# Head of a one-core decoder layer: x loaded first, the first modulation chunk in two halves of 256 columns, bias rows copied by VectorE

## Chip, cores, metric

The kernel runs on one core of a Trainium2 chip. The metric is device time in microseconds (us), the median of the runs; smaller is better.

## The reference, cut to what matters

One decoder layer on x of 256 tokens by 2048 columns: a SwiGLU feed-forward block, token mixing (eight MLA heads and eight NSA heads), a second SwiGLU block and a last RMSNorm. Each block's input is an RMSNorm of x, scaled and shifted by columns of a modulation vector `mod`, which is a product of one row, silu(c), with a 2048 by 18432 matrix. What the change touches is the head: `mod`'s first columns, the norm of x, the first panels of the first feed-forward block, and a table of relative position biases that is needed much later.

```python
mod = jax.nn.silu(c) @ w_ada[l] + b_ada[l]
sh1, sc1, g1, sh2, sc2, g2, sh3, sc3, g3 = jnp.split(mod, 9, axis=-1)
h = modulate(rms_norm(x, norm_ffn1[l]), sh1, sc1)
x = x + 0.5 * g1[:, None, :] * swiglu(h, w1_gate[l], w1_up[l], w1_down[l])
```

## The kernel before

All of x stays in SBUF (two tiles of 128 tokens). Weights stream in panels of 256 rows by 512 columns (512 KB) through a ring of four buffers, `raw`. ScalarE rounds a panel to `w_hi` (`hi`), VectorE subtracts to get the rest, `w_lo` (`lo`), and TensorE does twelve 128x512 matmuls for a panel (three products for each of two k tiles and two token tiles). The activations are kept the same way, as `hT_hi` and `hT_lo`.

**The start.** The first eight chunks of `mod` (512 columns each; a chunk is 4 MB of `w_ada`) come as sixteen halves of eight k tiles (2 MB), through a ring of three buffers `ada_half`. `start_half` multiplies a half with silu(c), as 16 matmul instructions of 32 output rows, summed in four groups of partitions. `add_start` adds the bias row `b_row`, `turn_start` turns the 512 columns with four transposes, `sum_start` sums the groups into `mod_cols`, and `first_scale` makes the scale columns of four k tiles of x. With them `first_tmp` (VectorE), `first_hi` (ScalarE) and `first_low` (VectorE) make one round, that is two k tiles of `hT_hi` and `hT_lo`, out of x that TensorE has transposed (`turn_norm`). One chunk serves two rounds and four panels (`first_panel(i, 0..3)`). The loop over i = 0..7 does: transpose x for round 2i+1, panel 0, panel 1, the two halves of the next chunk, panel 2, turn the next chunk, transpose x, panel 3.

**Ahead of the loop.** TensorE turns the small vectors (`v_rows`), multiplies half 0, makes nine rows of position biases (`bias_rows`: two instructions a row, with 33 rows of the array in use, 384 columns), multiplies half 1, spreads the norm's factors over the partitions (`spread_rstd`), and turns chunk 0. ScalarE copies the nine bias rows out of PSUM and squares x in between. VectorE makes the norm's factors (`norm_x`) and goes through chunk 0.

**The order of loads.** The SP queue issues half 0, half 1, panels 0 to 3, halves 2 and 3, panels 4 to 7, halves 4 and 5, and so on, in this order: a load that waits holds up those behind it. A panel's load waits until `lo` of the panel four before it is done; half i from 3 on waits until half i-3 is multiplied. The ScalarE queue issues the identity, six vectors, the one-hot bucket table, two position tables (`pe_sb`), the bias table `rel_sb`, and last x in one transfer of 2 MB. TensorE's first instruction waits for all ten constants. GpSimd spreads `rel_sb` to `rel_rep` once it has landed, and TensorE's bias rows wait for that.

Of the kernel before, what the change touches and what calls it, by code (L numbers as in the profile page):

```python
# [59 lines left out]
START_STEPS = 9  # L60
HALF = KD // 2
# [84 lines left out]
def count_chunks():  # L146
# [14 lines left out]
    for (stage, u), chunks in of.items():  # L161
        for q, a in chunks:
            if stage in ("start", "dn0", "win", "mid") or (stage == "late" and u > 0):
                before[q] = (uses[a], last[a], None if last[a] is None else steps[last[a]] + 1)
# [97 lines left out]
def decoder_layer(nc, x, c, w_ada, b_ada, norm_ffn1, w1_gate, w1_up, w1_down, norm_mix, w_in,  # L262
# [21 lines left out]
    with ExitStack() as ctx:  # L284
# [127 lines left out]
        def win_copied(c_end):  # L412
# [14 lines left out]
        const_landed, x_landed, rel_landed = sem("const_landed"), sem("x_landed"), sem("rel_landed")  # L427
        rel_set, rel_rep_set = sem("rel_set"), sem("rel_rep_set")
        ones_set, rows_set = sem("ones_set"), sem("rows_set")
# [15 lines left out]
                                 "k_turned", "kT_copied", "kT64_copied", "v_turned_c", "pe_turned", "cmp_read",  # L445
                                 "kpe_done", "cw_used", "hid_done", "hid_turned", "hidT_copied",
                                 "kc_mm", "kc_copied", "vc_copied", "gates_exp",
                                 "cmp_taken", "cmp_ready", "cmp_exped",
                                 "cmp_turned", "cmp_copied", "cmp_pv", "cmp_o", "cmp_w_landed",
                                 "rope_landed", "pads_set", "cmp_pads_set", "pick_set")}  # L450
# [37 lines left out]
        half_used = sem("half_used")  # L488
        half_landed = [sem(f"half_landed{s}") for s in range(HALF_RING)]
# [59 lines left out]
        def _(sp):  # L549
# [86 lines left out]
            def load_half(i):  # L636
# [105 lines left out]
        def _(pool):  # L742
            pool.memset(b_row[:, :, :], 0.0).then_inc(rows_set, 1)
            pool.memset(silu_pad[:, :, :], 0.0).then_inc(rows_set, 1)
            pool.memset(ones[:, :], 1.0).then_inc(ones_set, 1)
            pool.wait_ge(rel_landed, 16)
            pool.wait_ge(rel_set, 2)
            pool.tensor_copy(rel_rep[:, :, :], rel_sb[:, :].unsqueeze(2).broadcast_to([BUCKETS + 1, HEADS + 1, P]))\
                .then_inc(rel_rep_set, 1)
# [36 lines left out]
            pool.wait_ge(A["pads_set"], 4)  # L786
# [21 lines left out]
        def _(pe):  # L808
# [33 lines left out]
            def start_half(i):  # L842
# [13 lines left out]
                mm.then_inc(half_used, 1)  # L856

# [179 lines left out]
            pe.wait_ge(const_landed, 16 * 10)  # L1037
# [5 lines left out]
            def first_panel(i, e):  # L1043
# [7 lines left out]
                panel(Unit("gu0", u), j, (hT_hi, hT_lo), j // 2 * 2, 2 * (j % 2), j < 2, j >= KD - 2)  # L1051
# [9 lines left out]
            start_half(0)  # L1061
            pe.wait_ge(rel_rep_set, 1)
            bias_rows(0, HEADS + 1)
            start_half(1)
            pe.wait_ge(ones_set, 1)
            spread_rstd("ffn1", T_BANK)
            turn_start(0)
            pe.wait_ge(rstd_b_done, 1)
            turn_norm("ffn1", 0, x_tile)
            for i in range(START_CHUNKS):  # L1070
# [5 lines left out]
                first_panel(i, 1)  # L1076
# [54 lines left out]
            def beside_win(p, j):  # L1131
# [5 lines left out]
                if (p, j) == (3, 2):  # L1137
                    pe.wait_ge(gat["row_done"], 2)
                    pe.transpose(ps[:, MISC_BANK, 0:32], pe_sb[:, 0:P], id32)
                    pe.transpose(ps[0:ROPE, MISC_BANK, 32:64], pe_sb[:, P:DK], id32)  # L1140
                    pe.transpose(ps[:, MISC_BANK, 64:96], pe_sb[:, DK:DK + VD], id32).then_inc(A["pe_turned"], 1)
# [16 lines left out]
            def compress(m):  # L1158

                (which, l0), slot = cmp_part(m), m % CMP_RING  # L1160
                if m == 0:
                    pe.wait_ge(A["cmp_pads_set"], 3)
# [10 lines left out]
            def turn_cmp_values():  # L1173
# [6 lines left out]
                mm.then_inc(A["v_turned_c"], 1)  # L1180
# [65 lines left out]
            def turn_rope_keys():  # L1246
# [5 lines left out]
                pe.wait_ge(A["pads_set"], 4)  # L1252
# [58 lines left out]
            pe.wait_ge(A["vc_copied"], 2 * HPG)  # L1311
# [137 lines left out]
        def _(act):  # L1449
# [217 lines left out]
            def copy_bias_rows(first, last):  # L1667

                for h in range(first, last):
                    act.wait_ge(rev_mm, h + 1)  # L1670
                    act.activation(rev_b[:, h, :], ps[:, bias_bank(h), 0:384], ACT.Copy, scale=1.0 / SCALE).then_inc(rev_done, 1)

            act.wait_ge(ones_set, 1)
# [11 lines left out]
            copy_bias_rows(4, 6)  # L1685
            copy_rstd("ffn1", T_BANK)
            copy_bias_rows(6, 8)
            first_hi(0)
            start_hi(0, 1)
            copy_bias_rows(8, HEADS + 1)  # L1690
# [180 lines left out]
        def _(dve):  # L1871
# [266 lines left out]

            norm_x("ffn1")
# [189 lines left out]
            def copy_positions():  # L2329
                dve.wait_ge(A["pe_turned"], 1)  # L2330
# [28 lines left out]
            for p in range(1, STAGES["win"][0]):  # L2359
                U = Unit("win", p)  # L2360
                for j in range(8):
# [14 lines left out]
                    if (p, j) == (4, 5):  # L2376
                        dve.wait_ge(A["v_turned_c"], 1)
# [22 lines left out]
            def copy_values():  # L2400
                dve.wait_ge(A["kc_mm"], 2)
                for g in range(GROUPS):
                    for h in range(HPG):
                        rows, cols = slice(32 * h, 32 * h + N_CMP), slice(h * VD, (h + 1) * VD)
                        dve.tensor_copy(v_cmp[rows, g, cols], ps[rows, 6 + g, cols]).then_inc(A["vc_copied"], 1)
# [228 lines left out]
```

## Time and profile before

| | us |
|---|---|
| median of 3 runs | 2054.48 (2054.35 to 2056.19) |
| span of the profiled execution, first to last instruction | 2052.7 |
| median less that span | 1.8 |
| TensorE busy | 2019.7 (98% of the span) |
| first panel's first matmul starts at | 32.52 |

The profile is read from the head outward: which engine holds the chain in the first 40 us, at which granted clock TensorE works there, and how near the DMA engines and VectorE are to being the bound in the periods of about 16.3 us that follow.

### The profile page before, as it was taken

What the parts mean: (1) busy time and instruction counts of PE and PEld (TensorE: products, weight loads), DVE (VectorE), ACT (ScalarE), POOL (GpSimd) and SP (SyncE); (2) the same over time, 40 slices, a digit from 0 to 9 for tenths busy, and PEclk for the clock granted to TensorE, in tenths of its full rate; (3) what the DMA queues carried; (4) which work ended last, traced back from release to release, by engine and by line L of the source; (5) the groups of instructions that cost most, each with busy time, mean ns of one, the idle gap of its engine ahead of it and who ended that gap; (6) DMA issues with size and microseconds to landing.
All of it is one profiled execution on the core that took longest, in us unless ns stands there. A gap on an engine that the chain in (4) does not pass through costs nothing.

```text
span 2052.7 us, 26825 instructions
## 1 busy us (share of the span) xinstructions
PE 2019.7 (98%) x9299; PEld 1602.7 (78%) x9299; DVE 1393.5 (68%) x1852; ACT 876.4 (43%) x1127; POOL 36.6 (2%) x56
## 2 busy tenths in 40 slices
PE   7999999999999999999999999999999999999998
PEld 4668888788888888787787878788888888888886
DVE  3557878877778888996556669777774455445454
ACT  4334344344443333543445644544444444434343
POOL 0000000000000000000005000000000000000000
PEclk8999999999999999999999999999999999999999
DMA  9988988899899889798966148599986677676654
GB/s 359 386 314 308 355 318 297 282 299 279 275 320 327 309 308 343 234 367 282 295 195 240 42 147 303 165 281 291 294 249 195 193 206 203 194 217 199 199 185 134
DMA packets 341269, 533.10 MB, mean 260 GB/s; under 512 B 80825, under 2 KB 95252, under 8 KB 340280
## 3 DMA queue, kind: packets, MB, share of 16 engines
q1 hardware_dynamic: 340280, 527.81, 77.8%
q10 hardware_dynamic: 896, 4.06, 0.5%
q8 instruction: 57, 0.93, 0.2%
q14 instruction: 36, 0.29, 0.0%
HBM read 520.04 MB, written 3.89 MB: 255 GB/s over the span
## 4 chain that ended last, share of the span: by engine, by line
PE 94%; DVE 2%; issue 1%; ACT 1%; DMA 1%; ACTq 0%; SPq 0%
PE ps L810 29%; PE ps L812 29%; PE ps L811 29%; PE ps L854 2%; PE ps L839 1%; PE ps L872 1%; DVE ada_acc L1903 1%; PE ps L1333 1%; PE ps L1336 1%; PE ps L1363 1%; DVE w_lo L1885 1%; PE ps L1168 0%; PE ps L1058 0%; ACT w_hi L1457 0%; DMA raw<-in_w_uq_dram 0%
## 5 line engine op out<-in xcount | busy, mean ns | idle before, releaser
L1457 ACT ACTIVATE w_hi<-raw 128x1024 fp32r<-128x1024 f32 (+1 forms) x657 | 689.1, 1054 | 931.5 <-PE ps L812 554.7
L1885 DVE TENSOR_TENSOR w_lo<-raw,w_hi 128x1024 fp32r<-128x1024 f32 (+1 forms) x657 | 796.4, 1220 | 402.4 <-ACT w_hi L1457 398.3
L810 PE MATMUL ps<-w_hi,hT_hi 128*128 128x512 f32 (+1 forms) x1856 | 742.0, 400 | 7.2 <-DVE hT_lo L2020 4.3
L812 PE MATMUL ps<-w_hi,hT_lo 128*128 128x512 f32 (+1 forms) x1856 | 732.1, 394 | 0.0
L811 PE MATMUL ps<-w_lo,hT_hi 128*128 128x512 f32 (+1 forms) x1856 | 732.0, 394 | 0.0
L810 PEld LDWEIGHTS ps<-w_hi,hT_hi 128*128 128x128 f32 x1856 | 350.0, 189 | 102.1 <-issue 14.2
L812 PEld LDWEIGHTS ps<-w_hi,hT_lo 128*128 128x128 f32 x1856 | 350.1, 189 | 83.8
L811 PEld LDWEIGHTS ps<-w_lo,hT_hi 128*128 128x128 f32 x1856 | 350.4, 189 | 80.0 <-issue 0.5
L1903 DVE SCALAR_TENSOR_TENSOR ada_acc<-ada_raw,silu_c,ada_acc 128x512 f32<-128x512 f32 x420 | 315.6, 751 | 8.1
L810 PE MATMUL ps<-w_hi,actT_hi 128*128 128x512 f32 x704 | 280.0, 398 | 0.0
L812 PE MATMUL ps<-w_hi,actT_lo 128*128 128x512 f32 x704 | 279.1, 396 | 0.0
L811 PE MATMUL ps<-w_lo,actT_hi 128*128 128x512 f32 x704 | 279.1, 396 | 0.0
L812 PEld LDWEIGHTS ps<-w_hi,actT_lo 128*128 128x128 f32 x704 | 132.6, 188 | 32.3
L810 PEld LDWEIGHTS ps<-w_hi,actT_hi 128*128 128x128 f32 x704 | 132.6, 188 | 32.1
L811 PEld LDWEIGHTS ps<-w_lo,actT_hi 128*128 128x128 f32 x704 | 132.6, 188 | 31.8
L1922 DVE TENSOR_REDUCE mod_cols<-ps 128x4 f32<-128x512 f32 (+1 forms) x36 | 24.8, 690 | 75.8 <-PE ps L839 75.8
L2046 DVE TENSOR_TENSOR silu_gate<-silu_gate,ps 128x512 f32<-128x512 f32 x42 | 27.0, 684 | 45.4 <-PE ps L812 45.4
L1463 ACT ACTIVATE silu_gate<-ps 128x512 f32<-128x512 f32 x42 | 22.8, 596 | 34.6 <-PE ps L812 34.6
L854 PE MATMUL ps<-ada_half,silu_pad 128*32 128x512 f32 x256 | 32.8, 653 | 0.7 <-ACT silu_pad L1610 0.7
L1797 ACT ACTIVATE probs<-probs,neg_max 128x128 f32<-128x128 f32 (+1 forms) x48 | 21.4, 447 | 23.3 <-DVE neg_max L2448 23.2
L1590 ACT ACTIVATE proj<-ps 128x512 f32<-128x512 f32 (+1 forms) x20 | 11.5, 573 | 33.3 <-PE ps L812 33.3
L2448 DVE CUSTOM_DVE_ANT_0 probs<-ps,bias_toeplitz 128x128 f32<-128x128 f32 (+1 forms) x48 | 15.2, 354 | 13.8 <-PE ps L1336 13.8
(235 smaller groups left out, 929.7 us busy)
## 6 DMA issues: line engine op xcount, KB each, us to landing
ada_raw<-in_w_ada_dram SPq DMA_DIRECT2D x224, 512.0 KB, 5.6
raw<-in_w_gate_dram SPq DMA_DIRECT2D x176, 512.0 KB, 4.8
raw<-in_w_up_dram SPq DMA_DIRECT2D x176, 512.0 KB, 5.0
raw<-in_w_down_dram SPq DMA_DIRECT2D x176, 512.0 KB, 4.8
raw<-in_w_in_dram SPq DMA_DIRECT2D x72, 512.0 KB, 5.8
ada_half<-in_w_ada_dram SPq DMA_DIRECT2D x16, 2048.0 KB, 12.7
raw<-in_w_out_dram SPq DMA_DIRECT2D x32, 512.0 KB, 5.0
actT_lo<-norm_tmp SPq DMA_DIRECT2D x240, 32.0 KB, 3.2
```

The source lines that it names most:

```text
L810: pe.matmul(bank, lhs_hi, rhs_hi, start=start, stop=False)
L811: pe.matmul(bank, lhs_hi, rhs_lo, start=False, stop=False)
L812: return pe.matmul(bank, lhs_lo, rhs_hi, start=False, stop=stop)
L839: mm = pe.transpose(ps[:, ADA_BANK, b * P:(b + 1) * P], acc[:, a, b * P:(b + 1) * P], ident[:, :])
L854: mm = pe.matmul(ps[32 * g:32 * g + 32, ROW_BANK[q % 2], :], silu_pad[:, k, :], ada_half[:, i % HALF_RING, kk * CW:(kk + 1) * CW], start=k ...
L1457: act.activation(part(U, w_hi, s), part(U, raw, s), ACT.Copy).then_inc(hi_done, 1)
L1463: act.activation(act_sg[:, t, :], ps[:, t, :], ACT.Silu).then_inc(gu[f]["silu_done"], 1)
L1797: act.activation(probs[:, u % 2, sl], probs[:, u % 2, sl], ACT.Exp, bias=neg_max[:, u, t:t + 1], scale=-1.0, accum_out=row_sum[:, u, t:t + ...
L1885: dve.tensor_tensor(part(U, w_lo, s), part(U, raw, s), part(U, w_hi, s).bitcast(F32), ALU.subtract)\
L1903: dve.scalar_tensor_tensor(acc[:, a, :], ada_raw[:, slot, kk * CW:(kk + 1) * CW], silu_c[:, k:k + 1], b_row[:, a, :] if k == 0 else acc[:, ...
L1922: dve.tensor_reduce(mod_cols[:, bass.ds(col * 4, 4)], ps[:, ADA_BANK, :].rearrange("p (b n) -> p b n", b=4), AX.X, ALU.add)\
L2046: dve.tensor_tensor(act_sg[:, t, :], act_sg[:, t, :], ps[:, 2 + t, :], ALU.mult)\
```

## The change

x is loaded by the SP queue, ahead of everything else there, as two transfers of one token tile each. Chunk 0 is no longer split by k tiles but by columns: part 0 has columns 0 to 255 with all sixteen k tiles, part 1 the other 256. Each part comes in two transfers of 1 MB, with rows of 1 KB; part 1's load stands behind panels 0 and 1. A part is multiplied, summed, turned and made into scale columns by itself (`start_part`, `add_part`, `turn_part`, `scale_part`); part 1 follows on TensorE after panel 0, and its transposes stand between the two token tiles of panel 1. TensorE makes the bias rows ahead of any product with `w_ada`. VectorE copies them all, ahead of the norm; ScalarE squares tile 0 before silu(c) and tile 1 after it. TensorE's first instruction waits for seven constants; the bucket table and `rel_sb` come next and have one semaphore, and the two position tables have another. Some semaphores are merged elsewhere in the kernel, with the same order of work.

```diff
@@ SP queue
+                if q == 0:
+                    for b in range(2):
+                        ks = slice(b * HALF, (b + 1) * HALF)
+                        sp.dma_start(ada_half[:, i, :].rearrange("p (k n) -> p k n", k=KD)[:, ks, :],
+                                     w_ada_t[:, ks, col + i * PART:col + (i + 1) * PART]).then_inc((part_landed, half_landed)[b][i], 16)
+                    return
+            for t in range(TT):
+                sp.dma_start(x_sb[:, t, :], x_t[:, t, :]).then_inc(x_landed[t], 16)
             load_half(0)
-            load_half(1)
             for i in range(START_CHUNKS):
                 for j in range(4):
+                    if (i, j) == (0, 2):
+                        load_half(1)
                     gate_up(0)(Unit("gu0", i // 4), i % 4 * 4 + j)
@@ TensorE
+            def start_part(i, b):
+                if (i, b) == (0, 0):
+                    pe.wait_ge(silu_c_done, 2)
+                pe.wait_ge((part_landed, half_landed)[b][i], 16)
+                for kk in range(HALF):
+                    k, g = b * HALF + kk, kk % 4
+                    mm = pe.matmul(ps[32 * g:32 * g + 32, ROW_BANK[0], i * PART:(i + 1) * PART], silu_pad[:, k, :],
+                                   ada_half[:, i, k * PART:(k + 1) * PART], start=k < 4, stop=k >= KD - 4)
+                if b == 1:
+                    mm.then_inc(half_used, 1)
+            def turn_part(i):
+                pe.wait_ge(acc_step, (PART_STEPS, START_STEPS)[i])
+                for b in (2 * i, 2 * i + 1):
+                    mm = pe.transpose(ps[:, ADA_BANK, b * P:(b + 1) * P], acc[:, 0, b * P:(b + 1) * P], ident[:, :])
+                mm.then_inc((part_turned, acc_turned)[i], 1)
-            pe.wait_ge(const_landed, 16 * 10)
+            pe.wait_ge(const_landed, 16 * 7)
...
-            start_half(0)
-            pe.wait_ge(rel_rep_set, 1)
+            pe.wait_ge(rows_set, 4)
             bias_rows(0, HEADS + 1)
-            start_half(1)
-            pe.wait_ge(ones_set, 1)
+            start_part(0, 0)
+            pe.wait_ge(rows_set, 3)
             spread_rstd("ffn1", T_BANK)
-            turn_start(0)
+            start_part(0, 1)
+            turn_part(0)
             pe.wait_ge(rstd_b_done, 1)
             turn_norm("ffn1", 0, x_tile)
+            start_part(1, 0)
             for i in range(START_CHUNKS):
...
-                first_panel(i, 1)
+                if i == 0:
+                    start_part(1, 1)
+                first_panel(i, 1, (lambda t: turn_part(1) if t == 1 else None) if i == 0 else None)
@@ ScalarE
-            dma(bucket_sb[:, :], bucket_c).then_inc(const_landed, 16)
-            dma(pe_sb[:, 0:DK], pe_cmp_k[0]).then_inc(const_landed, 16)
-            dma(pe_sb[:, DK:DK + VD], pe_cmp_v[0]).then_inc(const_landed, 16)
             act.wait_ge(rel_set, 2)
             dma(rel_sb[0:BUCKETS, 0:HEADS], rel_bias).then_inc(rel_landed, 16)
-            dma(x_sb[:, :, :], x_t).then_inc(x_landed, 16)
+            dma(bucket_sb[:, :], bucket_c).then_inc(rel_landed, 16)
+            dma(pe_sb[:, 0:DK], pe_cmp_k[0]).then_inc(pe_landed, 16)
+            dma(pe_sb[:, DK:DK + VD], pe_cmp_v[0]).then_inc(pe_landed, 16)
+            first_squares(0)
...
-            copy_bias_rows(0, 4)
-            act.wait_ge(x_landed, 16)
-            for u in range(D // CW):
-                x_squares("ffn1", None, Unit("dn0", u))
+            first_squares(1)
             root("ffn1", TT)
+            copy_rstd("ffn1", T_BANK)
@@ VectorE
+            def copy_bias_rows():
+                for h in range(HEADS + 1):
+                    dve.wait_ge(rev_mm, h + 1)
+                    dve.tensor_scalar(rev_b[:, h, :], ps[:, bias_bank(h), 0:384], 1.0 / SCALE, None, ALU.mult)\
+                       .then_inc(rev_done, 1)
+            def add_part(i):
+                cols = slice(i * PART, (i + 1) * PART)
+                dve.wait_ge(half_used, i + 1)
+                dve.wait_ge(b_landed[0], 16)
+                dve.tensor_tensor(acc[:, 0, cols], ps[:, ROW_BANK[0], cols], b_row[:, 0, cols], ALU.add)\
+                   .then_inc(acc_step, (PART_STEPS, START_STEPS - PART_STEPS)[i])
+            copy_bias_rows()
             norm_x("ffn1")
-            add_start(0)
+            add_part(0)
+            scale_part(0)
+            first_tmp(0)
             start_lo(0, 0)
-            sum_start(0)
-            first_scale(0)
-            first_tmp(0)
             first_low(0)
             start_lo(0, 1)
+            add_part(1)
+            scale_part(1)
             first_tmp(1)
             first_low(1)
             start_lo(0, 2)
```

`scale_part(i)` waits for `turn_part(i)`, sums the groups of two column tiles into `mod_cols` (a reduce) and makes their two scale columns.

## Rows read from the trace of the kernel before

**Rows 1.** The page, part 4: the chain that ended last, by engine.
```profile
PE 94%; DVE 2%; issue 1%; ACT 1%; DMA 1%; ACTq 0%; SPq 0%
```

**Rows 2.** Busy time by stretch: stretch, us, engines; last PEclk, DMA share, GB/s.
```profile
15.70:18.90 3.20, 3.20 (x11) 1.87 (x10) 0.00 (x0) 2.21 (x5) 0.00 (x0) 0.98 1.01 381
19.10:22.40 3.30, 3.30 (x7) 1.75 (x6) 0.00 (x0) 3.24 (x11) 0.00 (x0) 0.50 1.05 388
...
29.30:32.60 3.30, 1.11 (x9) 0.64 (x7) 2.39 (x5) 1.84 (x4) 0.00 (x0) 0.98 1.04 387
32.80:36.00 3.20, 3.20 (x9) 2.49 (x10) 2.50 (x4) 2.44 (x4) 0.00 (x0) 0.52 1.04 387
...
56.10:72.40 16.30, 16.30 (x93) 11.12 (x92) 9.31 (x13) 5.45 (x6) 0.00 (x0) 1.00 1.05 386
```

**Rows 3.** Timeline, 10 to 33 us: start, duration, engine, line, tiles [idle before].
```profile
10.98 1.14 POOL L748 COPY rel_rep<-rel_sb 33x1152 f32<-33x1152 f32 x1 [8.68 <-DMA rel_sb<-in_rel_bias_dram]
...
11.64 3.64 PE L854 MATMUL ps<-ada_half,silu_pad 128*32 128x512 f32 x16 [0.69 <-ACT silu_pad L1610]
...
15.21 8.53 PE L1058 MATMUL ps<-bucket_sb,rel_rep 33*128 33x384 f32 x18
...
19.06 0.33 PEld L1058 LDWEIGHTS ps<-bucket_sb,rel_rep 33*128 33x128 f32 x1 [0.27 <-issue]
...
19.70 0.33 PEld L1058 LDWEIGHTS ps<-bucket_sb,rel_rep 33*128 33x128 f32 x1 [0.31 <-issue]
...
24.07 0.16 DVE L1943 TENSOR_REDUCE stat<-x_sq 128x2 f32<-128x8 f32 x1 [12.84 <-ACT norm_tmp L1496]
...
25.75 0.48 DVE L1973 TENSOR_SCALAR diag_rstd<-ident,stat 128x128 f32<-128x128 f32 x2
27.24 1.22 PE L882 MATMUL ps<-diag_rstd,ones 128*128 128x128 f32 x4
...
28.04 1.22 DVE L1885 TENSOR_TENSOR w_lo<-raw,w_hi 128x1024 fp32r<-128x1024 f32 x1
...
28.26 0.98 PE L839 MATMUL ps<-ident,ada_acc 128*128 128x128 f32 x4
...
29.27 0.69 DVE L1922 TENSOR_REDUCE mod_cols<-ps 128x4 f32<-128x512 f32 x1
...
30.20 0.88 DVE L2118 SCALAR_TENSOR_TENSOR norm_tmp<-ps,scale_cols,rstd_b 128x256 f32<-128x256 f32 x2
31.11 0.63 ACT L1529 ACTIVATE hT_hi<-norm_tmp 128x512 fp32r<-128x512 f32 x1 [1.46 <-DVE norm_tmp L2118]
...
31.77 0.69 DVE L2127 TENSOR_TENSOR hT_lo<-norm_tmp,hT_hi 128x512 fp32r<-128x512 f32 x1 [0.70 <-ACT hT_hi L1529]
...
32.52 0.80 PE L810 MATMUL ps<-w_hi,hT_hi 128*128 128x512 f32 x1 [0.73 <-DVE hT_lo L2127]
```

**Rows 4.** Timeline, 43 to 60 us: chunk 1 on VectorE and TensorE, chunk 2's halves.
```profile
43.58 0.69 DVE L1914 TENSOR_TENSOR ada_acc<-ps,b_row 128x512 f32<-128x512 f32 x1
...
46.30 0.60 PE L839 MATMUL ps<-ident,ada_acc 128*128 128x128 f32 x4
...
56.12 3.64 PE L854 MATMUL ps<-ada_half,silu_pad 128*32 128x512 f32 x32
```

**Rows 5.** DMA issues at 5.37 us: tiles, queue, KB, us to landing.
```profile
rel_sb<-in_rel_bias_dram ACTq DMA_DIRECT2D x1, 1.0 KB, 5.6
```

**Rows 6.** Timeline, 2 to 5 us: SP's first large load, ScalarE's eighth issue.
```profile
2.14 1.05 SPq L649 DMA_DIRECT2D ada_half<-in_w_ada_dram  x2
...
4.04 0.44 ACTq L1601 DMA_DIRECT2D bucket_sb<-bucket_one_hot  x1
```

**Rows 7.** DMA issue at 41.80 us: half 5, us to landing.
```profile
ada_half<-in_w_ada_dram SPq DMA_DIRECT2D x1, 2048.0 KB, 12.9
```

**Rows 8.** DMA packets from 1013 to 1016 us.
```profile
DMA packets 927, 0.97 MB, mean 323 GB/s; under 512 B 24, under 2 KB 884, under 8 KB 927
```

**Rows 9.** DMA issue at 33.97 us: panel 5, us to landing.
```profile
raw<-in_w_up_dram SPq DMA_DIRECT2D x1, 512.0 KB, 7.3
```

More of the change, by code:

```diff
@@ L60 @@
 START_STEPS = 9
+PART_STEPS = 4
+PART = CW // 2
 HALF = KD // 2
@@ L163, in count_chunks @@
             if stage in ("start", "dn0", "win", "mid") or (stage == "late" and u > 0):
-                before[q] = (uses[a], last[a], None if last[a] is None else steps[last[a]] + 1)
+                taken = START_STEPS if last[a] is not None and last[a] < START_CHUNKS else 1
+                before[q] = (uses[a], last[a], None if last[a] is None else steps[last[a]] + taken)
             else:
@@ L426, in decoder_layer @@
         acc_turned, mod_done = sem("acc_turned"), sem("mod_done")
-        const_landed, x_landed, rel_landed = sem("const_landed"), sem("x_landed"), sem("rel_landed")
-        rel_set, rel_rep_set = sem("rel_set"), sem("rel_rep_set")
-        ones_set, rows_set = sem("ones_set"), sem("rows_set")
+        const_landed, rel_landed = sem("const_landed"), sem("rel_landed")
+        x_landed = [sem(f"x_landed{t}") for t in range(TT)]
+        part_turned, pe_landed = sem("part_turned"), sem("pe_landed")
+        rel_set = sem("rel_set")
+        rows_set = sem("rows_set")
         v_turned, v_done, silu_c_done = sem("v_turned"), sem("v_done"), sem("silu_c_done")
@@ L488, in decoder_layer @@
         half_used = sem("half_used")
+        part_landed = [sem(f"part_landed{i}") for i in range(2)]
         half_landed = [sem(f"half_landed{s}") for s in range(HALF_RING)]
@@ L1050, in first_panel @@
                     pe.wait_ge(spilled, 2 * j + 2)
-                panel(Unit("gu0", u), j, (hT_hi, hT_lo), j // 2 * 2, 2 * (j % 2), j < 2, j >= KD - 2)
+                panel(Unit("gu0", u), j, (hT_hi, hT_lo), j // 2 * 2, 2 * (j % 2), j < 2, j >= KD - 2,
+                      tile_ready=tile_ready)
             def bias_rows(first, last):
@@ L1600, in _, with first_squares @@
                     .then_inc(const_landed, 16)
-            dma(bucket_sb[:, :], bucket_c).then_inc(const_landed, 16)
-            dma(pe_sb[:, 0:DK], pe_cmp_k[0]).then_inc(const_landed, 16)
-            dma(pe_sb[:, DK:DK + VD], pe_cmp_v[0]).then_inc(const_landed, 16)
             act.wait_ge(rel_set, 2)
             dma(rel_sb[0:BUCKETS, 0:HEADS], rel_bias).then_inc(rel_landed, 16)
-            dma(x_sb[:, :, :], x_t).then_inc(x_landed, 16)
+            dma(bucket_sb[:, :], bucket_c).then_inc(rel_landed, 16)
+            dma(pe_sb[:, 0:DK], pe_cmp_k[0]).then_inc(pe_landed, 16)
+            dma(pe_sb[:, DK:DK + VD], pe_cmp_v[0]).then_inc(pe_landed, 16)
+            def first_squares(t):
+                act.wait_ge(x_landed[t], 16)
+                for c in range(D // CW):
+                    n = t * D // CW + c
+                    if n >= 2:
+                        act.wait_ge(nrm["ffn1"]["squares"], n - 1)
+                    act.activation(norm_tmp[:, c % 2, :], x_sb[:, t, c * CW:(c + 1) * CW], ACT.Square,
+                                   accum_out=x_sq[:, t, c:c + 1]).then_inc(nrm["ffn1"]["squares"], 1)
+            first_squares(0)
             act.wait_ge(v_done, 1)
@@ L1664, in down_unit @@
                         x_squares(("mix", "final")[f], res[U.stage]["x_added"], before(U))
[L1667 to L1673, printed above, removed]
+            act.wait_ge(rows_set, 3)
             load_root_table()
-            copy_bias_rows(0, 4)
-            act.wait_ge(x_landed, 16)
-            for u in range(D // CW):
-                x_squares("ffn1", None, Unit("dn0", u))
+            first_squares(1)
             root("ffn1", TT)
+            copy_rstd("ffn1", T_BANK)
             def start_hi(i, e):
@@ L2404, in copy_values @@
                         rows, cols = slice(32 * h, 32 * h + N_CMP), slice(h * VD, (h + 1) * VD)
[L2405 removed]
+                        dve.tensor_copy(v_cmp[rows, g, cols], ps[rows, 6 + g, cols]).then_inc(A["kc_copied"], 1)
             round_tmp("mla", 3)
```

52 lines of the change are left out of this document (31 added, 21 removed).

## The prediction

> **What bounds the kernel now.** I read the chain of work first: TensorE carries 94% of it [rows 1]. So the rest of the kernel is a fixed stream of matmuls, and a change in the head is worth what it does to the moment at which that stream runs without waiting. The busy time by stretch [rows 2] shows two things. From 56 us on TensorE has no gap in a period of 16.3 us, and the DMA engines are full as well: 386 GB/s, the same as the 387 and 388 GB/s that they moved while TensorE was not yet eating panels. The two run side by side at nearly the same pace, so the loads can hardly come sooner. And the granted clock in the head is mostly 0.50, the lower of the two levels (1.2 GHz, not 2.4).
>
> The timeline of the head [rows 3] shows what holds the first panel. Half 0 is multiplied at 11.64, and slowly: 16 instructions take 3.64 us, where 32 take the same later [rows 4], so this is the lower clock. The nine bias rows follow for 8.53 us. Meanwhile ScalarE squares x; VectorE waits 12.84 us for that, makes the norm's factors from 24.07 to 26.23, and then comes a chain of short steps over four engines that ends at 32.52, the first panel.
>
> **The clock during the bias rows.** They began at the upper level, which half 0 had brought (0.98 in 15.70 to 18.90), and while they ran without a gap it fell to 0.50 (19.10 to 22.40) [rows 2]. The weight loads show it: 0.64 us from one instruction to the next at 19.06 [rows 3]. So bias rows, which use 33 rows of the array, did not keep the clock up. In the change they run first, with nothing ahead of them that would raise it. I take all 18 instructions at 0.64: 11.5 us. At the upper level it would be half, 5.8.
>
> The Trainium skill (TensorE: Matmul & The Clock Gate, section "Why this matters for your kernels") says that a TensorE kept continuously busy gets the full clock. By that rule the bias rows would raise it themselves, which is the second rival below; the rows just named speak against it.
>
> **When the bias rows can begin.** They wait for GpSimd's copy, which began at 10.98 when `rel_sb` had landed, and took 1.14 [rows 3]; `rel_sb` landed 5.6 us after its issue [rows 5]. In the change `rel_sb` takes the queue's eighth place, at 4.04, and the bucket table follows 0.44 later [rows 6]. With the same 5.6 the latter lands at 10.1, the copy ends at 11.2, and the bias rows begin at 11.3. That is the early end. The late end: x now goes out on the SP queue ahead of all. x is 2 MB, 5.4 us at 387 GB/s; it can start about 1.3 us before the first half does today, at 2.14 [rows 6], because it no longer stands behind the bias row's wait. If the small loads wait behind all of x they land 5.4 - 1.3 = 4.1 us later, and the bias rows begin at 15.4. I take 11.5, near the early end, whose row is the same queue slot.
>
> **From there to the first panel.** The last copy on VectorE: 384 columns out of PSUM lie between 0.44 (one of the two of 256 columns in 0.88) and 0.69 for 512 [rows 3], say 0.55. The norm, queued behind the copies on VectorE, 2.2 as now (24.07 to 26.23). ScalarE's squares are off the path: with x landed early they are done before the ninth copy. Spreading the factors 1.25. Part 0's second transfer: half of 3.64, 1.8. Its add, 256 columns, 0.4. Two transposes, half of 0.98: 0.5. The reduce, 256 columns, 0.4; the scale columns, as the time from 29.96 to 30.20, 0.25. `first_tmp` 0.9. Then a cost of the reordering: `lo` of panel 0 (1.22) stood at 28.04, under the transposes, and cost nothing; now it stands between `first_tmp` and `first_low`, and hides only ScalarE's 0.63. So 1.2, then `first_low` 0.7. Handovers 0.3. In all 11.5 + 0.55 + 2.2 + 1.25 + 1.8 + 0.4 + 0.5 + 0.4 + 0.25 + 0.9 + 1.2 + 0.7 + 0.3 = 22.0 us. The first panel starts at 33.5, **1.0 later** than at 32.52. Moving x gains nothing by itself: VectorE can't begin the norm ahead of the ninth bias copy.
>
> **After the first panel.** Work that lay ahead of it now lies behind. Part 1's second transfer is multiplied between panels 0 and 1 (half of a half, 0.9 at the upper clock), and two transposes inside panel 1 (half of 0.60): **1.2 more**. What is late next is VectorE. It waits in `scale_part(1)` for those transposes, and queued behind on it are round 1 and `lo` of panels 2 and 3. Counted from the first panel's start, with 2.8 for a panel (twelve matmuls at 0.234; 16.3 is four panels, 3.6 for two halves, and transposes): panel 0, part, half of panel 1 and transposes end at 5.4; reduce and scale 6.0; `first_tmp` 6.9; `first_hi` and `first_low` 8.3; two `lo` 10.8; two more `lo`, of panels 4 and 5, 13.2; chunk 1's add 13.9. TensorE gets to turning chunk 1 after panel 1 (6.8), two halves (10.4) and panel 2 (13.2): it **waits 0.8**. Today this add ended at 44.27, 2.0 ahead of the transposes at 46.30 [rows 4].
>
> The clock: today the first 3.4 us of panels ran at 0.52 (32.80 to 36.00), after a stretch with 1.11 us of TensorE work in 3.30 [rows 2], which costs about 1.6. In the change part 1's first transfer fills some of that stretch, so between nothing and 1.6 is won back; transposes and a wait still come last, so I take **0.5**.
>
> The loads: SP is held at panel 6, which waits for `lo` of panel 2, done 9.5 after the first panel, at 43. What is queued ahead of it (x, chunk 0, panels 0 to 5, halves 2 and 3, 13.6 MB) takes 35 us at 387 GB/s and is through by 38 to 40, so the queue may stand empty for some 4 us. I cost this at nothing, because half 5 would land at about 58 (panels 6, 7 and two halves, 5.8 MB in some 14 us from 43) and is wanted at 57.9 + 2.5 = 60.4; today it landed at 41.80 + 12.9 = 54.7 [rows 7] and was wanted at 57.9 [rows 4]. Without that lead each further us of the empty queue would cost one. Rows of 1 KB: packets under 2 KB moved 323 GB/s [rows 8] against 386, so chunk 0's 4.2 MB cost 0 to 2.0 us of DMA time, under the same lead. The position tables, the merged semaphores and the bias copies taken off ScalarE go at nothing: ScalarE isn't late in the head then, and is idle over half of the start [rows 2].
>
> **Sum.** 1.0 + 1.2 + 0.8 - 0.5 = 2.5 us. The profiled span is 2052.7 and the median 1.8 above it; 2052.7 + 2.5 + 1.8 = **2057.0 us**. A measurement of this kernel can tell about 0.2%, 4.1 us, from no change: faster begins under 2050.4, slower over 2058.6.
>
> **Rivals.** First, **constants behind x**: the small loads wait for all of x, the bias rows begin at 15.4, and all that follows is 3.9 later: 2060.9. From a start past 13.1 on the result is slower by over 0.2%. For it: x's transfers are in the DMA queues first, and `rel_sb`, of 1 KB, took 5.6 us beside large loads. Against it: it took that long beside 4 MB of halves too. The Trainium skill (DMA: Bandwidth & Descriptors, "Issuing engines are not separate DMA queues") says that transfers of different engines' queues interleave on the same sixteen DMA engines; by it the small ones would be delayed in part, not by the whole of x. Chance 0.2.
>
> Second, **bias rows at the upper clock**: the first panel starts 5.8 earlier, at 27.7. But the gain stops at what is next: chunk 1's add has 2.0 of slack today and hangs on panel 5, which landed at 33.97 + 7.3 = 41.3 [rows 9], in a full DMA stream that starts 1.3 sooner and carries 0 to 2.0 more. So 2.0 is won, at most 3.3: 2052.5, at best 2051.2. Chance 0.14.
>
> Third, **the empty queue is not covered**: the loads run later than the lead, and TensorE waits for odd halves in a start that the DMA engines can't catch up in; 2 to 3 us on top, 2059.5. Chance 0.08.
>
> The forecast has 0.58, and 2055.3 to 2059.0 as its own range (bias rows from 11.3 to 12.5, the clock's 0 to 1.6). The range for 8 in 10 reaches from the second rival's best to the first rival's time, 2051.2 to 2061.0. Faster by over 0.2%: 0.04 (even the second rival's best stays inside). Slower by over 0.2%: the first rival, most of the third, and the end of the forecast's own range, 0.30. Within: 0.66.
>
> **What would show it.** In the changed kernel's timeline: the bias rows start near 11.5 and their instructions are 0.64 apart, with a granted clock of 0.50; the norm's first reduce directly behind the ninth VectorE copy; panel 0's `lo` between `first_tmp` and `first_low`; the first panel near 33.5; a wait of chunk 1's transposes for VectorE's add; SP waiting for `lo` at panel 6. Bias rows 0.32 apart, or a first panel ahead of 30, would make the forecast wrong; a copy of `rel_rep` that begins after 12 would point to the first rival.

## The result, and the profile after

The changed kernel takes **2060.54 us** (median of 5, 2058.22 to 2063.74), the kernel before 2054.48. The ratio on record is 1.0027, with a 95% interval of 1.0016 to 1.0038: slower by about 5.6 us by the ratio, by 6.1 us from median to median. The profiled execution has a span of 2058.7 us, 6.0 more than before.

**Where the 6 us arise.** One table does for all kernels of this study: start times on TensorE in the profiled execution, and how long it took from half 4 to half 6 (a period without a wait has 16.3).

| us | first panel | half 2 | turn of chunk 1 | half 4 | half 6 | half 4 to 6 | span |
|---|---|---|---|---|---|---|---|
| before | 32.52 | 39.82 | 46.30 | 56.12 | 72.41 | 16.29 | 2052.7 |
| after | 33.40 | 41.15 | 47.98 | 57.85 | 78.26 | 20.41 | 2058.7 |
| e1 | 33.23 | 40.47 | 46.94 | 56.76 | 73.05 | 16.29 | 2053.7 |
| e2 | 28.41 | 35.64 | 44.19 | 54.05 | 71.91 | 17.86 | 2052.4 |
| e3 | 29.39 | 36.63 | 44.30 | 54.17 | 70.47 | 16.30 | 2051.0 |
| e4 | 34.17 | 41.40 | 48.23 | 58.11 | 77.36 | 19.25 | 2059.3 |
| e5 | 35.97 | 44.36 | 50.84 | 60.65 | 81.04 | 20.39 | 2061.8 |
| e6 | 32.52 | 39.27 | 45.75 | 55.56 | 71.86 | 16.30 | 2052.0 |
| e7 | 34.70 | 42.19 | 48.66 | 58.48 | 76.84 | 18.36 | 2057.5 |
| e8, before again | 33.43 | 40.54 | 47.02 | 56.84 | 73.13 | 16.29 | 2053.3 |
| e9, after again | 34.48 | 42.39 | 49.21 | 59.08 | 79.74 | 20.66 | 2060.2 |
| e10, before again | 35.68 | 41.49 | 47.96 | 57.78 | 74.07 | 16.29 | 2054.1 |
| e11, after again | 34.34 | 41.91 | 48.73 | 58.60 | 77.88 | 19.28 | 2058.1 |

From half 6 to the end of the span all of them take 1980.0 to 1980.8 us (e4 alone 1981.9). So all that the change does is done by 78 us, and most of it between half 4 and half 6: 1.73 us are lost up to half 4, 4.12 behind it.

The head of the changed kernel: its timeline, 9 to 34 us, which answers to [rows 3].

```profile
9.59 1.14 POOL L763 COPY rel_rep<-rel_sb 33x1152 f32<-33x1152 f32 x1 [7.29 <-DMA bucket_sb<-bucket_one_hot]
...
10.78 11.88 PE L1093 MATMUL ps<-bucket_sb,rel_rep 33*128 33x384 f32 x18 [1.23 <-POOL rel_rep L763]
...
22.70 0.56 DVE L2181 TENSOR_SCALAR rev_b<-ps 128x384 f32<-128x384 f32 x1 [0.72 <-PE ps L1093]
23.17 0.15 DVE L1981 TENSOR_REDUCE stat<-x_sq 128x2 f32<-128x8 f32 x1
...
25.41 1.20 PE L916 MATMUL ps<-diag_rstd,ones 128*128 128x128 f32 x4 [0.89 <-DVE diag_rstd L2011]
...
31.53 1.22 DVE L1923 TENSOR_TENSOR w_lo<-raw,w_hi 128x1024 fp32r<-128x1024 f32 x1
...
33.40 0.80 PE L825 MATMUL ps<-w_hi,hT_hi 128*128 128x512 f32 x1
```

This is the head that was forecast: bias rows at the slow pace and first, the norm's reduce directly behind the ninth copy, `lo` of panel 0 just ahead of the first panel.

What follows isn't. TensorE's timeline from 41 to 82 us, the answer to [rows 4]:

```profile
41.15 3.64 PE L869 MATMUL ps<-ada_half,silu_pad 128*32 128x512 f32 x32
...
47.98 0.66 PE L854 MATMUL ps<-ident,ada_acc 128*128 128x128 f32 x4 [0.18 <-DVE ada_acc L1952]
...
57.85 1.92 PE L869 MATMUL ps<-ada_half,silu_pad 128*32 128x512 f32 x16
...
62.10 3.50 PE L869 MATMUL ps<-ada_half,silu_pad 128*32 128x512 f32 x16 [2.33 <-DMA ada_half<-in_w_ada_dram]
...
78.26 3.64 PE L869 MATMUL ps<-ada_half,silu_pad 128*32 128x512 f32 x32
```

The instructions of half 4 take 1.92 us, then TensorE waits 2.33 us for half 5 to land, and half 5's take 3.50. The reader is to see both losses: the wait, and the 1.6 us by which the same 16 instructions are slower behind it. The next view says why half 5 is late and what the clock does. It is busy time by stretch, with the columns of [rows 2]; the last three are the granted clock, the DMA share and GB/s:

```profile
39.00:40.00 1.00, 1.00 (x7) 0.83 (x6) 0.14 (x1) 0.00 (x0) 0.00 (x0) 1.00 0.22 78
41.00:44.00 3.00, 3.00 (x29) 0.94 (x32) 2.31 (x5) 2.57 (x4) 0.00 (x0) 1.00 0.00 0
44.00:45.00 1.00, 1.00 (x9) 0.28 (x2) 1.00 (x2) 0.90 (x1) 0.00 (x0) 1.00 0.19 12
45.00:46.00 1.00, 1.00 (x6) 0.78 (x6) 1.00 (x2) 0.00 (x0) 0.00 (x0) 1.00 0.75 125
46.00:48.00 2.00, 1.82 (x9) 1.15 (x7) 1.92 (x3) 0.11 (x1) 0.00 (x0) 1.00 0.98 345
48.00:62.00 14.00, 11.78 (x64) 8.31 (x64) 6.17 (x10) 3.28 (x4) 0.00 (x0) 1.00 1.04 381
62.10:65.60 3.50, 3.50 (x17) 0.66 (x17) 1.07 (x1) 1.86 (x2) 0.00 (x0) 0.54 1.06 390
```

From about 39.2 to 45 the DMA engines move next to nothing, though the kernel is bound by them and TensorE alike. In 62.1 to 65.6, behind the wait, the granted clock is 0.54: nearly all of it the lower level, 1.2 GHz. What SP did in the empty stretch, from its timeline:

```profile
34.51 0.37 SPq L561 DMA_DIRECT2D raw<-in_w_up_dram  x1
43.94 0.37 SPq L561 DMA_DIRECT2D raw<-in_w_gate_dram  x1
45.08 0.37 SPq L561 DMA_DIRECT2D raw<-in_w_up_dram  x1
...
45.86 1.38 SPq L661 DMA_DIRECT2D ada_half<-in_w_ada_dram  x2
47.29 4.71 SPq L561 DMA_DIRECT2D raw<-in_w_gate_dram  x1
```

SP issues nothing between 34.9 and 43.94, where panel 6 waits for `lo` of panel 2; panel 7 then waits for `lo` of panel 3, and halves 4 and 5 stand behind both. And what VectorE, which owes these two `lo`, did meanwhile, from its timeline:

```profile
33.26 1.22 DVE L1923 TENSOR_TENSOR w_lo<-raw,w_hi 128x1024 fp32r<-128x1024 f32 x1
...
38.14 0.42 DVE L2189 TENSOR_TENSOR ada_acc<-ps,b_row 128x256 f32<-128x256 f32 x1 [3.65 <-PE ps L880]
...
42.70 4.62 DVE L1923 TENSOR_TENSOR w_lo<-raw,w_hi 128x1024 fp32r<-128x1024 f32 x4
```

It idles 3.65 us in `add_part(1)`, waiting for TensorE to multiply part 1's second transfer, with the two `lo` queued behind; they take 2.44 and could have been done in that time (the second one only if ScalarE also makes `hi` of panel 3 ahead of round 1, as in e1). The chain that ended last goes this way, from VectorE over SP and the load to TensorE:

```profile
42.78 2.28 DVE w_lo L1923 x2
45.08 0.37 SPq L561
...
46.27 15.79 DMA ada_half<-in_w_ada_dram
62.10 3.50 PE ps L869 x16
```

### The profile page after: what moved, and what is told of

It is laid out like the page before. It is cut to its first block, busy times and chain, and to the rows that moved or that the text cites. A ratio compares the mean times of both kernels' runs of the same rounds, so it can differ in the third digit from the quotient of the medians.

```text
span 2058.7 us, 26899 instructions
## 1 busy us (share of the span) xinstructions
PE 2024.6 (98%) x9331; PEld 1605.0 (78%) x9331; DVE 1398.9 (68%) x1864; ACT 873.7 (42%) x1119; POOL 36.6 (2%) x56
## 4 chain that ended last, share of the span: by engine, by line
PE 93%; DVE 2%; issue 1%; DMA 1%; ACT 1%; SPq 0%; ACTq 0%
PE ps L825 29%; PE ps L827 29%; PE ps L826 29%; PE ps L869 1%; PE ps L906 1%; DMA ada_half<-in_w_ada_dram 1%; PE ps L854 1%; DVE ada_acc L1941 1%; DVE w_lo L1923 1%; PE ps L1372 1%; PE ps L1375 1%; PE ps L1402 1%; PE ps L1207 0%; ACT w_hi L1496 0%; DMA raw<-in_w_uq_dram 0%
## 5 line engine op out<-in xcount | busy, mean ns | idle before, releaser
L869 PE MATMUL ps<-ada_half,silu_pad 128*32 128x512 f32 x224 | 27.3, 626 | 2.3 <-DMA ada_half<-in_w_ada_dram 2.3
L1629 ACT ACTIVATE proj<-ps 128x512 f32<-128x512 f32 (+1 forms) x20 | 11.5, 573 | 32.7 <-PE ps L827 32.7
```

Source lines behind the costliest of these rows:

```text
L869: mm = pe.matmul(ps[32 * g:32 * g + 32, ROW_BANK[q % 2], :], silu_pad[:, k, :], ada_half[:, i % HALF_RING, kk * CW:(kk + 1) * CW], start=k ...
```

## Experiments

The ratios are those on record against the kernel before on the same chip, with 95% intervals; they aren't the quotient of the two medians that stand beside them, and differ from it by up to 0.0004. Two theories stood at the start. **A, the empty queue**: the new place of part 1 in VectorE's order holds SP at panels 6 and 7, the DMA engines run dry, and TensorE pays later in half 5. **B, the moved work**: the later first panel and what lies behind it.

**e1: the two `lo` ahead of part 1.**

```diff
             start_lo(0, 1)
+            start_lo(0, 2)
+            start_lo(0, 3)
             add_part(1)
             scale_part(1)
             first_tmp(1)
             first_low(1)
-            start_lo(0, 2)
-            start_lo(0, 3)
```

(and `start_hi(0, 3)` ahead of `first_hi(1)` on ScalarE)

> The changed kernel, with one move: VectorE rounds panels 2 and 3 of the start (`lo`) ahead of part 1's add, while it waits for that part anyway (it sat idle from 34.48 to 38.14 us), and ScalarE's `hi` of panel 3 goes ahead of round 1's `first_hi`. Theory A (the DMA queue ran empty because SP stood at panel 6 behind these two `lo`; half 5 then came 2.3 us late and the wait let TensorE's clock fall): SP issues panels 6 and 7 near 36 and 37.5 us instead of 43.9 and 45.1, no microsecond from 39 to 45 is left with the DMA engines idle, half 5 lands ahead of its use, no wait of TensorE for `ada_half`, granted clock 1.00 from 35 us on; 2.3 + 1.7 us are won back, 2056.4 (ratio to the kernel before 1.0010). Theory B (the later first panel and the work moved behind it carry the loss, and the wait for half 5 only takes the place of another one): within 1 us of the changed kernel, 2059.5 to 2060.5 (1.0025 to 1.0029).

Measured: 2056.42 us beside 2056.32, ratio 1.0004 [0.9995, 1.0013]. SP's timeline and, below it, the stretch that was empty:

```profile
34.34 0.37 SPq L561 DMA_DIRECT2D raw<-in_w_up_dram  x1
35.48 0.37 SPq L561 DMA_DIRECT2D raw<-in_w_gate_dram  x1
36.61 0.37 SPq L561 DMA_DIRECT2D raw<-in_w_up_dram  x1
37.89 0.25 SPq L651 DMA_DIRECT2D b_row<-in_b_ada_dram  x1
38.18 4.64 SPq L661 DMA_DIRECT2D ada_half<-in_w_ada_dram  x2
```

```profile
39.00:45.00 6.00, 6.00 (x44) 2.68 (x43) 4.81 (x8) 2.52 (x3) 0.00 (x0) 1.00 1.05 387
```

Panel 6 is issued 8.5 us sooner, the DMA engines stay at 387 GB/s, no half is waited for, half 4 to half 6 takes 16.29, and no loss can be told any more. Half 6 comes 5.2 us sooner than in the changed kernel: 4.1 of it arise between half 4 and half 6, the other 1.1 ahead of half 4, where the clock rose sooner in this execution (part 1's first transfer took 1.07 instead of 1.94) and chunk 1's turn had no wait. The first panel has hardly moved (33.23), and half 6 lies 0.64 behind the first profile of before, so B carries no more than that. (The profiled execution was the fastest of the eleven, 1.0 us under their median.)

**e7: one of the two.**

```diff
             start_lo(0, 1)
+            start_lo(0, 2)
             add_part(1)
             scale_part(1)
             first_tmp(1)
             first_low(1)
-            start_lo(0, 2)
             start_lo(0, 3)
```

> The changed kernel with the rest of panel 2 alone (not of panel 3) ahead of part 1's add on VectorE: panel 6 is issued near 36 instead of 43.9, panel 7 and halves 4, 5 stay near 44 to 46. Theory A (the time follows how long the DMA queue is empty): 0.5 MB moves into the gap, which shrinks by about 1.3 us, so half 5 lands some 1.3 earlier and the kernel gives back 1 to 2 us, ratio 1.0015 to 1.0023 beside 1.0027 for the changed kernel and 1.0004 with both. Theory B (what counts is VectorE's order as such, chunk 1 and part 1, not the loads): either all of it, 1.0005, or nothing, 1.0027.

Measured: 2058.73 beside 2054.77, 1.0015 [1.0006, 1.0024], between e1 and the changed kernel. TensorE's timeline:

```profile
61.29 1.92 PE L869 MATMUL ps<-ada_half,silu_pad 128*32 128x512 f32 x16 [0.89 <-DMA ada_half<-in_w_ada_dram]
66.97 0.65 PE L854 MATMUL ps<-ident,ada_acc 128*128 128x128 f32 x4 [0.74 <-DVE ada_acc L1952]
```

Half of the cure gives about half: the wait is 0.89 instead of 2.33 (chunk 2's turn then waits 0.74 for VectorE's add), the 16 instructions behind it stay at 1.92, and half 4 to half 6 takes 18.36, between 16.29 and 20.41 and below all three executions of the changed kernel (19.28 to 20.66). The intervals of the times alone overlap both neighbours'. B as it was put down for this run wanted all or nothing; what counts is how much VectorE's order leaves in the DMA queue, not that order as such.

**e5: the same hole in the kernel before.** One wait more, nothing of the change.

```diff
                 for j in range(4):
+                    if (i, j) == (1, 2):
+                        sp.wait_ge(half_used, 4)
                     gate_up(0)(Unit("gu0", i // 4), i % 4 * 4 + j)
```

> The kernel before with one added wait: SP issues panel 6 only when half 3 is multiplied (about 43.5 us instead of 37.28), so that panels 6, 7 and halves 4, 5 come as late as in the changed kernel. Nothing else of the change is in it. Theory A (the empty DMA queue by itself costs the time): the queue runs empty for 2 to 5 us before 46, half 5 lands near 61 instead of 54.7, TensorE waits 2 to 4 us for it at 57.9, and the kernel is 3 to 5 us slower than before, ratio 1.0015 to 1.0025. Theory B (the loss needs the rest of the change: rows of 1 KB, moved work, VectorE's order): the lead of the loads covers it, 0 to 1 us, ratio under 1.0006.

Measured: 2058.62 beside 2054.77, 1.0017 [1.0008, 1.0026]. TensorE's timeline:

```profile
64.84 2.97 PE L856 MATMUL ps<-ada_half,silu_pad 128*32 128x512 f32 x16 [2.27 <-DMA ada_half<-in_w_ada_dram]
```

The wait for half 5 appears (2.27), and the slower 16 instructions behind it (2.97), and half 4 to half 6 takes 20.39. The hole is enough by itself to bring the same loss, but it is longer here: no byte moves from 41 to 49 us. (The profiled execution was the slowest of the eleven, 5 us above the median, with bias rows at the slow pace throughout; e10 returns to that. Its times stand here for the mechanism, not the size.)

**e2: the bias rows on all rows of the array.** The table and `rel_rep` are padded from 33 to 128 partitions, and the added rows of `rel_rep` are zeros, so that the 18 instructions add products with zero and nothing else.

```diff
-            bucket_sb = sb("bucket_sb", [BUCKETS + 1, 384], within=s)
+            bucket_sb = sb("bucket_sb", [P, 384], within=s)
...
-            rel_rep = sb("rel_rep", [BUCKETS + 1, HEADS + 1, P], within=s)
+            rel_rep = sb("rel_rep", [P, HEADS + 1, P], within=s)
...
+            dve.memset(bucket_sb[:, :], 1.0).then_inc(rel_set, 1)
+            dve.wait_ge(rel_set, 3)
+            dve.memset(rel_rep[:, :, :], 0.0).then_inc(rel_set, 1)
```

> The changed kernel, with the bias rows' two operands padded from 33 to 128 partitions (zeros in one, ones in the other, so the sums are the same): same instructions, same columns, all 128 rows of the array in use. Theory A (the clock stays low because the bias rows use few rows of the array): the granted clock rises while they run, their instructions go from 0.64 to 0.32 us apart after the first few, the ninth copy ends near 19.5 instead of 23.3, the first panel starts near 28 instead of 33.4. Panels 6 and 7 are then issued near 38, while the queue still holds loads, so half 5 comes in time too: 2053 to 2055 (0.9995 to 1.0002). Theory B (the clock depends on something else: how long TensorE was idle before, or these instructions count for nothing however many rows they use): still 0.64 apart, first panel at 33.4, 2060.5 (1.0029).

Measured: 2054.87 beside 2056.32, 0.9993 [0.9984, 1.0002]. The timeline, matmuls, then weight loads (PEld):

```profile
11.35 8.22 PE L1093 MATMUL ps<-bucket_sb,rel_rep 128*128 128x384 f32 x18 [1.78 <-POOL rel_rep L763]
...
28.41 0.50 PE L825 MATMUL ps<-w_hi,hT_hi 128*128 128x512 f32 x1 [1.08 <-DVE hT_lo L2170]
```

```profile
14.72 0.34 PEld L1093 LDWEIGHTS ps<-bucket_sb,rel_rep 128*128 128x128 f32 x1 [0.30 <-issue]
15.36 0.34 PEld L1093 LDWEIGHTS ps<-bucket_sb,rel_rep 128*128 128x128 f32 x1 [0.30 <-issue]
15.86 3.09 PEld L1093 LDWEIGHTS ps<-bucket_sb,rel_rep 128*128 128x128 f32 x10 [0.17 <-issue]
```

Up to 15.36 the weight loads are 0.64 apart as with 33 rows, then ten of them take 3.09, 0.31 apart: the clock rose while the bias rows ran, which it did in none of the changed kernel's three executions. All that follows gains by it, and the first panel comes 5.0 us sooner than in the changed kernel, 4.1 sooner than before. But half 6 comes only 0.5 sooner than before (71.91 to 72.41): beside the moved work, most of that gain went to new waits, for halves 3 and 5 (1.04 and 0.39) and for chunk adds (0.66 and 0.74). SP is let go at 38.43, also 10 us behind the first panel, but now just as the loads run out: e2 nearly shuts the hole from the other side (39 to 45 us: 322 GB/s, where e1 has 387).

**e3: both.** The edits of e1 and e2 together.

> Both edits together: `lo` of panels 2 and 3 early, and bias rows on 128 rows. If the loads are what is next (chunk 1's add hangs on panel 5's landing, in a full DMA stream), the two don't add: first panel near 28, no empty queue, and yet only 1 to 3 us under the kernel before, 2051.5 to 2053.5 (0.9985 to 0.9995). If TensorE's own order set the time, the first panel's 5 us would come through: 2049 to 2050 (0.9975). If the bias rows stay at the lower clock, as the first edit alone, 2056.4 (1.0010).

Measured: 2053.04 beside 2056.32, **0.9987 [0.9978, 0.9996]**: the one version below the kernel before by more than its interval, and only just. The two gains don't add; that each alone already fills most of the hole would explain it. From 30 to 80 us its DMA engines move 386 GB/s, and the one wait that TensorE has there behind an engine, 0.75 for chunk 1's add, goes back over VectorE and ScalarE to a load, of panel 4 (ScalarE waits 2.43 for it). This fits loads that now set the pace.

**e6: the padding in the kernel before.** The edit of e2 alone.

> The kernel before with the bias rows alone changed: the table and rel_rep are padded from 33 to 128 rows (the added rows of rel_rep are zeros), so the same 18 instructions use all rows of the array. Theory A (the clock follows the rows in use, whatever ran ahead): the bias rows start at 15.2 as before and stay at the upper clock, 0.32 apart, 5.8 us instead of 8.53; the granted clock is 1.00 in 19 to 22 instead of 0.50. The norm still hangs on ScalarE's squares near 24, so the first panel comes only 0.5 to 1.5 earlier and its matmuls run fast: 1 to 2 us off, less what the full DMA engines don't give, ratio 0.9990 to 1.0000. Theory B (the clock falls for another reason, as the rows don't matter behind half 0): 8.5 us again, ratio 1.000.

Measured: 2053.79 beside 2054.77, 0.9992 [0.9983, 1.0001]. The rows took 7.20 us (8.53 in the first profile of before), where 5.8 was expected: their first weight loads were 0.64 apart, half 0 had not raised the clock here. The first panel came at 32.52, as in that profile, since the norm hangs on ScalarE. A gain of a size that can't be told from nothing.

**e4: x last again.** x back on the ScalarE queue behind the constants, in two transfers, and squared behind silu(c).

```diff
-            for t in range(TT):
-                sp.dma_start(x_sb[:, t, :], x_t[:, t, :]).then_inc(x_landed[t], 16)
             load_half(0)
...
             dma(pe_sb[:, DK:DK + VD], pe_cmp_v[0]).then_inc(pe_landed, 16)
+            for t in range(TT):
+                dma(x_sb[:, t, :], x_t[:, t, :]).then_inc(x_landed[t], 16)
```

> The changed kernel, with x loaded where it was: by the ScalarE queue behind all constants, now as two tiles, and both tiles squared after silu(c). One part of the change undone. Theory A (the norm is queued behind the ninth bias copy, so x may land 8 us later at no cost): squares end near 21, ahead of the ninth copy at 23.3, first panel within 0.3 us of 33.4, the rest as in the changed kernel, 2059.5 to 2061 (1.0024 to 1.0032). Rival (x first delays the small loads or chunk 0, or brings the norm forward): first panel off by 1 us or more either way.

Measured: 2060.86 beside 2056.32, 1.0024 [1.0015, 1.0034], like the changed kernel. GpSimd's copy of `rel_rep`, from the timelines of e4 and of e7, which has x first:

```profile
10.88 1.14 POOL L761 COPY rel_rep<-rel_sb 33x1152 f32<-33x1152 f32 x1 [8.57 <-DMA bucket_sb<-bucket_one_hot]
```

```profile
10.89 1.14 POOL L763 COPY rel_rep<-rel_sb 33x1152 f32<-33x1152 f32 x1 [8.59 <-DMA bucket_sb<-bucket_one_hot]
```

With x first the copy began at 9.59, 9.61, 10.52, 10.67 and 10.89 in five executions (the changed kernel's three, e1 and e7), with x last at 10.88. Where x stands is neither a gain nor a loss beyond that spread. The first panel, 34.17, is 0.8 from the 33.4 of the first profile, more than the 0.3 that was expected, but within the changed kernel's three (33.40 to 34.48).

**e8 to e11: both kernels twice more, unchanged**, since e5's head had left a doubt about what of one profile is steady.

> The kernel before once more, unchanged, for a second profiled execution. Asked: does the clock in its bias rows differ between executions? The profiled execution of e5, whose head is the same code, had them wholly at the lower clock (11.89 us, first panel 35.97). Theory A: it differs, and the rows take between 8.5 and 11.9 us, with the first panel between 32.5 and 36. Theory B: 8.53 and 32.52 again, and e5's was its own.

> The changed kernel once more, unchanged. Asked: what of its first profile is steady? Theory A (empty queue): panel 6 issued 10 to 10.6 us after the first panel's first matmul, no bytes moved for 3 us or more near 41 to 45, and TensorE waits 0.8 to 2.5 us for half 5, in every execution; the lower clock behind that wait may come or not. Theory B (an accident of the first profile): no wait for half 5.

> The kernel before a third time, for the same question as e8: the bias rows between 8.5 and 11.9 us, the first panel between 32.5 and 36 by theory A, 8.53 and 32.52 by theory B.

> The changed kernel a third time, for the same question as e9: a wait of 0.8 to 2.5 us for half 5 by theory A; and the start of its bias rows anywhere from 10.8 to 12.1, as e1 to e7 had it with the same order of loads.

Measured (one time each): before 2055.13 and 2055.90, after 2061.94 and 2059.89. The bias rows of before, from the timelines of e8 and e10:

```profile
16.01 8.75 PE L1058 MATMUL ps<-bucket_sb,rel_rep 33*128 33x384 f32 x18
```

```profile
15.27 11.88 PE L1058 MATMUL ps<-bucket_sb,rel_rep 33*128 33x384 f32 x18
```

So the kernel before has its bias rows at either pace, from one execution to the next: half 0 ahead of them raised the clock in two of its three profiles, and not in e5, whose head is the same. In the profiles little of it is left later: e10's first panel is 2.25 us behind e8's, but in e8 the lower clock then covers the panels' first microseconds, in e10 it doesn't (first panel to half 2: 7.11 and 5.81 us), and at half 6 they are 0.94 apart. The times on record say that it may matter more. Of the 59 runs of the kernel before beside e1 to e7, 25 have a mean granted clock of 0.995 or 0.996, as e8's profile, and take 2053.1 to 2055.4 us; 21 have 0.998 or 0.999, as e10's, and take 2056.1 to 2057.3; the other 13, at 0.997, lie between 2052.6 and 2059.0. That the pace of the bias rows makes this gap of some 2.3 us is likely but not shown, as no trace of the 59 is kept. The median of before moves with the mix, so differences of 1 or 2 us from it (e2, e3, e6) have to be read with that in mind. Half 5 in the changed kernel, from the timelines of e9 and e11:

```profile
63.64 3.43 PE L869 MATMUL ps<-ada_half,silu_pad 128*32 128x512 f32 x16 [2.63 <-DMA ada_half<-in_w_ada_dram]
```

```profile
62.34 1.93 PE L869 MATMUL ps<-ada_half,silu_pad 128*32 128x512 f32 x16 [1.81 <-DMA ada_half<-in_w_ada_dram]
```

The wait for half 5 is there each time (2.33, 2.63, 1.81; up to 2.5 was expected); the clock fell behind the two longer ones and not behind the shortest.

## Why the prediction was right in its range and wrong in its account

The likeliest case was 2057.0 with no difference that could be told; it came out 3.5 us above that, over the line of 2058.6 and over the forecast's own 2059.0. The measured 2060.54 lies inside the wide range, 2051.2 to 2061.0, but that is luck: its upper end is the time of the first rival, which didn't happen. What happened is the third rival, which had a chance of 0.08, and larger than it was priced. Step by step:

**Right.** The bias rows: 11.5 us from 11.5 was forecast; they took 11.88, and began at 10.78, 11.86 and 11.71. The first panel: 33.5 forecast, 33.40 measured (34.48 and 34.34 in e9 and e11), and nearly each term of that sum within 0.2 us: copy 0.56, norm 2.1, spreading 1.20, second transfer 1.94, `lo` 1.22. That it met 33.40 so closely is in part luck: the rows began 0.7 early, which hid that they and the steps behind them took 0.6 longer. The first rival, constants behind x, wanted a start at 15.4 and is out: no copy began after 10.89. Its price was wrong in itself, as x had landed by 8.7 (its second tile went out at 1.2 and took 7.5), so that even loads that waited for all of x need not have come late. The sentence of the Trainium skill that stood beside it (DMA: Bandwidth & Descriptors, "Issuing engines are not separate DMA queues") has transfers that different engines start interleave on the same DMA engines. The changed kernel's trace agrees with it: the bucket table, issued by ScalarE at 4.61, had landed by 9.59, ahead of chunk 0's first transfer, which SP had issued at 2.07 and which landed 9.8 us later, at 11.9:

```profile
ada_half<-in_w_ada_dram SPq DMA_DIRECT2D x1, 1024.0 KB, 9.8
```

**Right in kind, too large.** Up to half 4 the sum was 1.0 + 1.2 + 0.8 - 0.5 = 2.5; measured is 1.73. The moved work was 1.45 (1.07 for part 1's second transfer and 0.38 for its transposes) instead of 1.2. The clock gave back 1.0 instead of 0.5: panels 0 and 1 took 7.75 with those 1.45 in them, so 6.30, against 7.30 before, as only three matmuls were slow. TensorE's wait for chunk 1's add was 0.18 instead of 0.8. All told, 0.88 + 1.45 - 1.0 = 1.33 were lost up to half 2, and 0.40 more up to half 4, most of them (0.35) ahead of chunk 1's turn.

**The step that failed: the loads.** The prediction saw that SP would be held at panel 6 and that the queue would stand empty, and priced it at nothing, because half 5 would land at 58 and be wanted at 60.4. It was wanted at 59.8 and landed at 62.06. Three sizes were off, all the same way. SP was let go at 43.94, not 43. Panel 7 waits for a further `lo`, so the halves went out only at 45.86 and 46.27, and the engines moved next to nothing for nearly 6 us, not 4. And from SP's release half 5 took 18.1 us, where the prediction had 14 or 15, for 5.8 MB. That sum is wrong as it stands: panels 6, 7 and two halves are 5.24 MB, 13.5 us at 387 GB/s, and 5.8 MB would be 15.0. More than either was moved, because the loads issued behind half 5 moved beside it: the landings of the two issues at 46.27 and 47.29, half 5 and panel 8, are

```profile
ada_half<-in_w_ada_dram SPq DMA_DIRECT2D x1, 2048.0 KB, 15.8
raw<-in_w_gate_dram SPq DMA_DIRECT2D x1, 512.0 KB, 16.1
```

From 45 to 62 us the stretches above moved 0.1 + 0.7 + 5.3 = 6.1 MB, so some 0.9 MB, 2.4 us at 381 GB/s, went to what was issued behind half 5 (that is worked out, not tested); the rest is mostly the start, nothing up to 45 and 0.8 MB in the three us behind it. Then the clock: a wait on TensorE was priced at its own length, but here it brought the lower clock with it, another 1.6 us. Together 2.33 + 1.6, nearly the 4.12 lost behind half 4; the third rival had 2 to 3. e1 takes the hole out and the loss goes, e7 takes out a part, e5 puts it into the kernel before.

The error is one of method. A lead of 2.4 us, left over by an estimate some 15 us long, was taken to cover the longest stall in the head. The prediction itself wrote that without that lead each further microsecond would cost one; at that, the third rival's chance should have been near the forecast's. And it listed what was queued behind `scale_part(1)` on VectorE, but priced what that list does to TensorE's turn (0.18 us in the end), and put what it does to SP at nothing.

**The second rival** didn't come to pass, but e2 shows what it would have brought: a first panel at 28.41 and a half 6 half a microsecond ahead of before, less than the 2.0 that it was priced at. Its reason why the gain stops, a full DMA stream and chunk 1's add, was right: e2's new waits are for loads and for chunk adds. The rule of the Trainium skill that went with it (TensorE: Matmul & The Clock Gate, "Why this matters for your kernels"), to keep TensorE continuously busy for the full clock, doesn't hold for these instructions: 18 of them ran 11.88 us without a gap at the slow pace. With 128 rows in use the same stream did speed up.

## What to carry to other kernels

Where a wait is put into an engine's order, follow what is queued behind it through to the queue that issues the loads: a 3.65 us idle of VectorE, an engine with time to spare, became an empty DMA queue and came back 20 us later as a wait of TensorE. Do first the work that lets a load go, above all where DMA and TensorE run at the same pace and neither can catch up. And read the clock in the head from the spacing of instructions.

## What the runs showed of the hardware

- **The granted-clock column doesn't tell the start.** In e10 the stretch from 15 to 20 us has 1.00 there, with the bias rows at 0.64 us each; the kernel before had 0.50 at that same pace [rows 2, 3].

```profile
15.00:20.00 5.00, 5.00 (x12) 2.56 (x9) 0.00 (x0) 1.47 (x3) 0.00 (x0) 1.00 1.03 391
```

The changed kernel likewise shows 1.00 through all of its slow bias rows. The forecast that its trace would show 0.50 there was wrong for that reason, though the pace was right.

- **Rows in use and the clock.** The same instructions stayed 0.64 apart over 11.88 us with 33 rows, and went from 0.64 to 0.31 with 128 rows, most of them zeros (e2). Each of the three executions with 128 rows sped up while they ran (8.22, 8.70 and 7.20 us in e2, e3 and e6); of the ten with 33 rows none did, and two, which began at the upper clock, fell.
- **A wait can cost more than its length.** Behind waits of 2.33, 2.63 and 2.27 us for a half, its 16 instructions took 3.50, 3.43 and 2.97 us; behind waits of 1.81, 1.39 (e4) and 0.89 they took 1.92 or 1.93.
